# Two half-panel GpSimd instructions joined into one in the hi/lo split of the weights

## What was changed

Each pair of half-panel instructions on GpSimd becomes one instruction over the whole panel of 128 x 1024. The semaphore increments stay on the instruction that ends the step, and no wait is added or removed.

```diff
         @block.gpsimd
         def _(pool):
-            half = TP * P // 2
-
             def high(slot):
-                pool.tensor_scalar(w_hi[:, slot, 0:half], w_raw[:, slot, 0:half], 1.0, 1.0, ALU.mult, ALU.mult)
-                pool.tensor_scalar(w_hi[:, slot, half:], w_raw[:, slot, half:], 1.0, 1.0, ALU.mult, ALU.mult).then_inc(hi_made, 1)
+                pool.tensor_scalar(w_hi[:, slot, :], w_raw[:, slot, :], 1.0, 1.0, ALU.mult, ALU.mult).then_inc(hi_made, 1)
 
             def low_then_high(slot, made, landed, used):
 
@@ -1446,8 +1443,7 @@
                 if used is not None:
                     pool.wait_ge(panel_used, used)
                 pool.wait_ge(hi_made, made)
-                pool.tensor_tensor(w_lo[:, slot, 0:half], w_raw[:, slot, 0:half], w_hi[:, slot, 0:half].bitcast(F32), ALU.subtract)
-                pool.tensor_tensor(w_lo[:, slot, half:], w_raw[:, slot, half:], w_hi[:, slot, half:].bitcast(F32),
+                pool.tensor_tensor(w_lo[:, slot, :], w_raw[:, slot, :], w_hi[:, slot, :].bitcast(F32),
                                    ALU.subtract).then_inc(panel_made, 1)
                 if landed is not None:
                     high(after)
```

## The program it belongs to

```python
def _sqrelu_mlp(h, w1, w2):
    return jnp.square(jax.nn.relu(h @ w1)) @ w2

for i in range(DEPTH_2):          # 4 layers
    h = _rmsnorm(x, norm_mix_g[i])
    mix = ...                     # recurrent, spatial-gating or short-convolution mixer
    x = x + mix
    x = x + _sqrelu_mlp(_rmsnorm(x, norm_mlp_g[i]), mlp_w1[i], mlp_w2[i])
```

## Baseline

| | |
|---|---|
| time, median of 3 | 3401.66 us (3395.42 to 3403.39) |
| profiled execution, its own time | 3395.42 us |
| its span | 3393.4 us |
| granted TensorE clock, mean | 0.96 |
| busy: TensorE matmul | 3144.4 us, 93% |
| busy: TensorE weight load | 2510.9 us, 74% |
| busy: VectorE | 1777.6 us, 52% |
| busy: ScalarE | 715.4 us, 21% |
| busy: GpSimd | 2213.2 us, 65% |
| panel loads | 513 of 512 KB, 3.3 us from issue to landing |

### Its profile

How to read it: one execution, slowest core, us unless ns; L and a number is a source line. 1 busy time by engine, 2 the same in 40 slices (tenths; PEclk the granted TensorE clock), 3 DMA queues, 4 the chain that set the end, 5 groups by cost and what they waited for, 6 DMA issues and landing times.

```text
span 3393.4 us, 38735 instructions
## 1 busy us (share of the span) xinstructions
PE 3144.4 (93%) x13568; PEld 2510.9 (74%) x13568; DVE 1777.6 (52%) x1942; ACT 715.4 (21%) x1200; POOL 2213.2 (65%) x2056
## 2 busy tenths in 40 slices
PE   6878899988899888999999999999999999889998
PEld 3666547866677666788878888888788887668886
DVE  7876762278866688422244522265532258853223
ACT  3245451121100233211112211110211113321110
POOL 4622206767777576677766777777777777667774
PEclk8989899989999899999999999999999999899999
DMA  6600003222222222223232223223232222223231
GB/s 238 243 25 32 31 1 106 95 73 80 72 90 81 68 81 81 82 98 98 94 106 81 95 97 99 93 94 99 93 97 95 99 93 87 75 81 99 93 99 68
DMA packets 86010, 306.69 MB, mean 90 GB/s; under 512 B 9552, under 2 KB 10064, under 8 KB 85632
## 3 DMA queue, kind: packets, MB, share of 16 engines
q1 hardware_dynamic: 82512, 297.73, 26.3%
q10 hardware_dynamic: 3376, 7.24, 0.6%
HBM read 302.84 MB, written 2.10 MB: 90 GB/s over the span
## 4 chain that ended last, share of the span: by engine, by line
PE 70%; DVE 23%; issue 3%; ACT 3%; SPq 1%; DMA 0%; DVEq 0%; ACTq 0%
PE acc L1487 65%; DVE ff_conv L1364 6%; DVE rec_rec_x L1877 2%; DVE rec_rec_in L1906 2%; PE side L724 1%; DVE rec_rec_u L1919 1%; DVE ff_conv L1362 1%; DVE rec_rec_x L1917 1%; DVE ff_lo L1373 1%; DVE square_sum L1821 1%; PE acc L702 1%; DVE ada_more L1098 1%; DVE rec_rec_in L1904 1%; DVE state L1244 1%; SPq L494 1%
## 5 line engine op out<-in xcount | busy, mean ns | idle before, releaser
L1449 POOL TENSOR_TENSOR w_lo<-w_raw,w_hi 128x512 fp32r<-128x512 f32 x513 | 692.3, 1350 | 1112.1 <-PE acc L1487 1080.0
L1487 PE MATMUL acc<-h_hi,w_hi 128*128 128x512 f32 x2224 | 892.7, 401 | 103.6 <-DVE ff_hid L1370 28.2
L1487 PE MATMUL acc<-h_lo,w_hi 128*128 128x512 f32 x2224 | 881.0, 396 | 0.0
L1487 PE MATMUL acc<-h_hi,w_lo 128*128 128x512 f32 x2224 | 879.8, 396 | 0.0
L1450 POOL TENSOR_TENSOR w_lo<-w_raw,w_hi 128x512 fp32r<-128x512 f32 x513 | 743.3, 1449 | 0.0
L1487 PEld LDWEIGHTS acc<-h_hi,w_hi 128*128 128x128 f32 x2224 | 425.9, 192 | 221.0 <-DVE ff_hid L1370 34.1
L1487 PEld LDWEIGHTS acc<-h_hi,w_lo 128*128 128x128 f32 x2224 | 426.3, 192 | 88.5
L1487 PEld LDWEIGHTS acc<-h_lo,w_hi 128*128 128x128 f32 x2224 | 427.0, 192 | 86.0 <-issue 1.7
L1438 POOL TENSOR_SCALAR w_hi<-w_raw 128x512 fp32r<-128x512 f32 x513 | 455.7, 888 | 37.7 <-DMA w_raw<-in_weights 37.7
L1839 DVE TENSOR_TENSOR x<-acc,x 128x512 f32 (+1 forms) x160 | 110.7, 692 | 591.5 <-PE acc L1487 591.5
L1487 PE MATMUL acc<-mlp_hid_hi,w_hi 128*128 128x512 f32 x1024 | 398.3, 389 | 0.0
(11 more groups left out here) (323 smaller groups left out, 3819.3 us busy)
## 6 DMA issues: line engine op xcount, KB each, us to landing
w_raw<-in_weights SPq DMA_DIRECT2D x513, 512.0 KB, 3.3
ada<-in_ada SPq DMA_DIRECT2D x36, 512.0 KB, 5.8
ada_more<-in_ada SPq DMA_DIRECT2D x10, 512.0 KB, 18.4
x<-in_x ACTq DMA_DIRECT2D x16, 256.0 KB, 7.0
out<-x SPq DMA_DIRECT2D x8, 256.0 KB, 2.2
cvec<-in_cvec ACTq DMA_DIRECT2D x1, 1024.0 KB, 6.0
ada_n<-in_ada SPq DMA_DIRECT2D x2, 512.0 KB, 17.4
xc<-in_ctx SPq DMA_DIRECT2D x1, 1024.0 KB, 16.8
```

The lines of the kernel that those rows point to most:

```text
L1449: pool.tensor_tensor(w_lo[:, slot, 0:half], w_raw[:, slot, 0:half], w_hi[:, slot, 0:half].bitcast(F32), ALU.subtract)
L1487: ins = pe.matmul(out, lhs, rhs, start=start, stop=stop, skip_group_check=group)
```

## Forecast, written ahead of the run

The prediction saw the chain as 70% TensorE and 23% VectorE, with TensorE pacing GpSimd. From 3401.7 us, +5 for lone VectorE meetings and -2 for the start-up gave about 3404 us, range 3389 to 3428.

## On the chip

Slower: a run takes 0.95% more time than it did.

The changed kernel takes 3428.06 us, median of 4 runs (3427.66 to 3432.18), against 3398.54 us for the kernel before, median of 4 runs (3394.05 to 3403.39). The ratio is 1.0095 with a 95% interval of 1.0079 to 1.0111: it is slower, by about 29.5 us.

A forecast was written before the change was run, and what follows sets the result against it.

The forecast's parts named there:

- within 0.3%: Whole kernel: time within 0.3% of the kernel before, chance 0.54, against 0.12 for faster and 0.34 for slower.
- 3401.7 + 5 - 2: Whole kernel: 3401.7 us, plus 5 for lone VectorE meetings, minus 2 for start-up gains; the prediction gave about 3404 us.
- what GpSimd itself gains is worth nothing: GpSimd's weight preparation: savings from removing 2 x 513 instructions fall into its idle time, worth 0 us at the end.
- only VectorE can carry the change to the end: VectorE beside GpSimd on two SBUF operands: they slow each other, and VectorE, 23% of the chain, can reach the end.
- the sum is the same where VectorE has work queued: Queued VectorE work: one wait of about 2.1 us replaces two of 1.0, so joining halves leaves the sum unchanged.
- lone arrivals as the only loss: Gaps of VectorE's 23%: lone operations arriving in a subtraction's first half lose about 1 us; 5 meetings give +5 us.
- the slower rival: VectorE's 780 us of chain: waits double at some 25 lone meetings of 1 us, 3427 us; slower by over 0.3%: 0.34.
- the start-up: Kernel start: GpSimd would be interrupted less, a gain of about 2 us.
- what a handover costs: GpSimd and VectorE on the chain: each handover has cost 0.04 us or more, and joining halves their number.
- The rival on the faster side: GpSimd and VectorE hand over half as often, giving about 3388 us; faster by over 0.3%: 0.12.

## Review

### Why the prediction was wrong

The prediction was 3404 us, between 3389 and 3428, with "within 0.3%" as the likeliest. Measured were 3428.06 us and a ratio of 1.0095: at the very top of the range, and slower by 0.95% where about 0.1% was forecast. (The terms, 3401.7 + 5 - 2, add up to 3404.7.)

**The main cause.** VectorE and GpSimd wait for each other's whole instruction when both work on SBUF, and in VectorE's chain of taps the wait is not in proportion to the instruction's length: one whole instruction costs VectorE 0.20 us more than its two halves. Besides, more of GpSimd's work comes to meet VectorE when it is done in whole instructions. A tap of the depthwise convolution, one VectorE operation on 128 x 512, takes 0.75 us alone, 1.66 behind half a subtraction and 2.77 behind a whole one, 0.98 and 1.42 behind the rounding: 2.28 us of waits for a panel in halves, 2.68 for a panel done whole. Where VectorE's chain bounds the kernel that reaches the end. The stage of the convolutional feed-forward, from its first to its last tap, grew from 344.8 to 369.5 us; with halves put back there alone it took 345.2 us and the kernel 3409.07 us, which is 19 of the lost 29.5 us.

**Right: what GpSimd itself gains is worth nothing.** The prediction said that a shorter GpSimd falls into idle time. It was busy 292.7 us less, its idle time ahead of the subtraction grew by 331 us, and the kernel was slower. The whole subtraction took 2.40 us, and the next instruction started 2.36 after it; 2.5 had been forecast. So joining saves GpSimd itself 0.14 us (2 x 1.25 - 2.36) and costs VectorE 0.20.

**Right: only VectorE can carry the change to the end.** Its busy time rose by 99.1 us with the same instructions, TensorE's waits for ff_hid, the product that ends VectorE's taps, rose from 36.4 to 58.1 us, and with GpSimd's work cut to 8 columns all taps took 0.75 us. The Trainium skill, "SBUF — State Buffer", section "Who interferes with whom", says that a VectorE instruction with two SBUF inputs, or in a two-port mode, and a GpSimd instruction that reads SBUF exclude each other for the whole instruction. The trace agrees: ff_lo, the subtraction with two SBUF operands that splits that product, took 2.90 us instead of 0.69, and ff_hid, with an operand in PSUM, 0.69 us always. The first tap, with one SBUF operand, took 2.48 us instead of 0.55; whether it runs in a two-port mode no row shows.

**Wrong, the step that failed: "the sum is the same where VectorE has work queued".** It took one wait of 2.1 us as equal to two of 1.0. Measured were 2.02 against 2 x 0.91 for the subtraction and 0.66 against 2 x 0.23 for the rounding, 0.20 us more for each pair joined, where a tap waits. The rows at hand hinted at it: the added 1.0 us was already shorter than the 1.29 us of a half, and it was 0.91, since line 1877 takes 0.75 us alone and not the 0.68 of another line's subtraction. A wait that falls short of each instruction by a fixed amount does not keep its sum when two become one. Over the 55 panels that GpSimd makes during the feed-forward that is 22 us where the sum had 0. The two joinings, each made alone, cost at least as much: in that stage the subtraction alone joined cost 14.6 us (10.9 by the price), the rounding alone 11.1 (11.3 by the price). And the sum wasn't conserved in a second way. A burst that ends sooner leaves GpSimd idle in VectorE's pauses, with 2.8 us of work in 48.6 us of pauses instead of 15.1 in 48.7, and the work that was done there now stands ahead of VectorE. VectorE's waits in the stage came to 90% of what they would be if every panel met it fully, where they had been 82%. By an estimate from these shares the dearer meetings are some 18 of the 29.8 us that VectorE's operations grew by in the stage, and the larger share some 12.

**Wrong: lone arrivals as the only loss.** The prediction put the loss at 5 operations that arrive alone, and the slower rival at 25, with 3427 us. That number is met by luck. In the feed-forward alone ff_lo was hit in 13 of 22 tiles, mostly for 2.2 us, where it had been hit in 9 for up to 1.1. Yet when TensorE gave the slot back one matmul later, ff_lo was almost never hit (791 ns on average for 1936), the operations queued behind it paid instead, and the kernel took 3435.14 us, not less. So who arrives alone does not set the loss; the work that meets VectorE at all does, in the queue too.

**Wrong in sign: the start-up.** The prediction had about 2 us gained there, with GpSimd interrupted less. The kernel after was 3.8 us behind at 90 us: ten VectorE products of 128 x 1024 on the critical chain, with ten short operations between them, took 23.6 us for 18.3 while GpSimd prepared the first weights. Nearly each of them waited for one GpSimd instruction, and that was now a whole one (3.41 us behind a whole subtraction, 2.30 behind a half, 1.22 alone). Per pair joined the wait was the same there within 0.03 us; more of GpSimd's work stood ahead of the chain.

**Wrong in sign: what a handover costs.** The rival on the faster side supposed that each handover costs 0.04 us or more, and came to 3388 us without saying how many handovers lie on the chain (13.7 us would be some 340). More handovers for the same work made the kernel faster. With four pieces for each step it took 3334.35 us, ratio 0.9811 (0.9795 to 0.9828), with 4108 GpSimd instructions for 2056.

What stays open: about 30% of the loss in the profiles lies ahead of the feed-forward, where the kernel after is 11.6 us behind, and it remained when only the feed-forward was put back in halves. Longer VectorE operations are seen there (those of the start-up, and that of line 1192 took 2.97 us at most, for 1.19), but no run put halves back there alone. Nor does a run show why a tap's wait falls 0.20 us short, while that of ff_lo behind a whole is twice that behind a half (2.21 and 1.10 us), or change GpSimd's share of work in the pauses by itself.

### What to carry to other kernels

Before joining instructions of an engine off the critical path, look for another engine on that path that waits for the length of one instruction. If it does, several short ones can be cheaper than one long one, as they were here. Price a meeting from the trace by the sharp groups of one operation's duration (here 0.75 us alone, 0.98 and 1.66 behind the two kinds of halves). Then count meetings per unit of work, since a fixed part by which each wait falls short makes the sum depend on the number. Weigh this only in stages that the waiting engine bounds: behind the feed-forward VectorE was busy 50 us longer and the kernel lost 3.2 us. Shorter pieces also let the background work slide into the pauses of the critical engine; a sign that the limit nears is that the background engine itself begins to be waited for, as with four pieces for each step (TensorE waited 26.8 us for `w_lo`).

### What the runs showed of the hardware

- The wait of a tap, a VectorE operation with two SBUF operands in a queue of such, grew with the columns of the GpSimd instruction ahead of it along a line that starts 0.20 us below zero: 0.015 or 0.356 us at 256 columns, 0.229 or 0.910 at 512, 0.663 or 2.018 at 1024 (rounding or subtraction). For ff_lo, which follows a pause of VectorE, and for the start-up products the wait behind a whole was twice that behind a half, within 0.03 us (2.21 and 1.10; 2.19 and 1.08).
- The Trainium skill, "SBUF — State Buffer", section "SBUF: two separate sides", calls the port pair that VectorE and GpSimd share "an **exclusive lock**, not a bandwidth split". The trace agrees in that an operation waits for nearly the whole of the other's instruction (2.02 us behind one of 2.40). If each wait were in proportion to the instruction's length, joining would be neutral for the same work met; measured at the taps was 0.20 us more for each pair joined.
- With GpSimd's work cut to 8 columns of each panel the kernel took 160.7 us less than the 3399.31 before, 48.2 of them less busy time of TensorE at a higher mean granted clock (one run). With quarters instead of halves it took 65 us less, with all the work done (3399.42 - 3334.35).
